# Expert rows moved to SP in quads, expert weights on ScalarE's queue

## The chip, the cores and the metric

The kernel runs on one core of one Trainium2 chip. The metric is the device time of one execution in microseconds (us); before the change it is 1378.42 us, the median of 3 runs (1373.96 to 1380.96).

The engines go by short names in the rows: PE is TensorE (PEld its weight loads), DVE is VectorE, ACT is ScalarE, POOL is GpSimd, SP is SyncE, which here issues DMAs only. A q behind a name stands for the engine's sequencer, which waits, branches and issues DMAs in the order of the program.

## The reference

Two decoder layers over 512 tokens of width 1024, all in float32. Each layer has a first part (input projection, a gated linear recurrence and a latent attention with four heads side by side, output projection, layer norm) and then a mixture of experts, which is where the change lies:

```python
def moe_ffn(x2, router_w, router_bias, w_exp_gate, w_exp_up, w_exp_down):
    expert_idx, gates = route(x2, router_w, router_bias)     # 2 of 16 experts per token
    ...                                                      # rows sorted by expert, padded into blocks
    def expert_block(args):
        xb, e = args
        hb = jax.nn.silu(xb @ w_exp_gate[e]) * (xb @ w_exp_up[e])
        return hb @ w_exp_down[e]
    ...                                                      # weighted sum of a token's two results
    return jax.ops.segment_sum(y_sorted * g_sorted[:, None], tok, num_segments=n_tok)
...
    return layer_norm(DN_ALPHA * x + f.reshape(bsz, seq, d), ln2_g, ln2_b)
```

An expert's gate and up matrices are 1024 x 512 each, its down matrix is 512 x 1024: 4 MB and 2 MB in float32.

## The kernel before

The first part of a layer ends with the layer norm and the routing. Then comes what this text calls a stretch, the expert loop of that layer.

**Rows.** Each expert's rows are padded to whole sub-blocks of 32 rows (`SUB`). How many an expert has stands in `nblk`, which each engine reads into a register, so the loops over sub-blocks have counts known only at run time. GpSimd scatters the 512 tokens twice (once for each chosen expert) into `xbuf` in HBM with eight indirect DMAs (L1424). Sub-blocks 0 to 3 do not come from there: TensorE picks their rows out of `x` with 0/1 matrices (`pick_rows`). All later ones are fetched from `xbuf` into `xg`, which has eight slots of 128 KB (a sub-block's 32 rows laid over 128 partitions, `lanes`). GpSimd copies a slot into `xs` (`take_rows`, L1434), TensorE transposes it (`turn_next`), VectorE copies that to `xt` (L1337).

**Work of a sub-block.** `gate_up` is 32 matmuls (64 records in the trace), ScalarE applies the silu to one half of the result (L937), VectorE multiplies (`hb`, L1327), TensorE transposes `hb` (L684) and VectorE copies it to `ht` (L1344). `down` of a sub-block is run in the next sub-block's turn, behind its `gate_up` and `turn_next`. VectorE copies the result from PSUM into one of eight slots of `yb` (`take_y`, L1313), from where it is stored in `xbuf` over the fetched rows.

**Who issues what.** ScalarE issues fetches and stores of rows. After the silu of every second sub-block it calls `store()` (waits for the scatters, for `yevd`, that is two results copied, and for `yst`, that is all earlier stores landed; then two DMAs) and `fetch()` (waits for `xg_in`, all earlier fetches landed; then two DMAs). SP issues the weights. The ring has three expert slots (`DEEP`) of six transfers of 1 MB (four for gate and up, two for down). Experts 0 and 1 and 2 are loaded ahead of the stretch. From expert 3 on each transfer waits for the slot to be free (`gu_free`, `dn_free`, which TensorE signals by a small transpose, L625) and for the landing of the one issued two before it, so at most two are in flight (L351 to L360). SP also fetches sub-blocks 4 to 7 (L346 to L350).

**End of the stretch.** ScalarE stores the last pair, waits for all landings, and signals `allst` by a small activation (L953). GpSimd then gathers each token's two results (L1461), VectorE adds them with their gates (L1365), and the layer norm ends the layer.

Of the kernel before, what the change touches and what calls it, by code (L numbers as in the profile page):

```python
# [7 lines left out]
I32 = mybir.dt.int32  # L8
# [4 lines left out]
P = 128  # L13
D = 1024
SEQ = 512
DEPTH = 2
# [32 lines left out]
GATE_UP = (0, 2, 1, 3)  # L49
# [55 lines left out]
def build(nc, a, out):  # L105
    with ExitStack() as ctx:
# [47 lines left out]
        xg = at(179, "xg", [P, 8, WIDE])  # L154
        yb = at(187, "yb", [P, 8, WIDE])
        xt = at(195, "xt", [P, 2, LANES, SUB])
        ht = at(196, "ht", [P, 2, 2, SUB])
        sg = at(197, "sg", [P, WIDE])
        hb = at(198, "hb", [P, WIDE])
        choose = at(199, "choose", [P, TT, P])  # L160
        xs = at(203, "xs", [P, WIDE])
# [52 lines left out]
        cnt, nb, cum = (cols(N_EXP) for _ in range(3))  # L214
        pre, first, tmp2, dst = sel, rank, masked, use
        iota = cols(P)
        idx = cols(2 * TT).bitcast(I32)
        nblk = cols(N_EXP).bitcast(I32)
# [8 lines left out]
        def lanes(ap):  # L227
# [10 lines left out]
            rwd lbm lbd cntd gu_free dn_free first_in xrd xgd chosen1 gud yd xcp hbz chain_d mixs_l mixs_m nz lnm lnm_p chosen scd c4d xal  # L238
# [4 lines left out]
        pair_in = [[sem(f"pair_in{r}_{t}") for t in range(PAIRS)] for r in range(DEEP)]  # L243
# [7 lines left out]
                   vd=2 * TT, stdd=2 * TT, lnx=2 * TT, lng=2 * TT, lnb=TT + 1, lnp=TT - 1, lnm=TT + 1, rwd=1, gu_free=N_EXP, dn_free=N_EXP, first_in=64, xrd=4, xgd=3, chosen1=1, hbz=1, lbm=1, lbd=1, cntd=1, lnm_p=TT - 1, x1d=TT, x1e=TT, lg=TT, sgd=TT,  # L251
# [5 lines left out]
        def landed(ly, e, t):  # L257

            return pair_in[e % DEEP][t], 16 * (ly * EXPERTS_IN[e % DEEP] + e // DEEP + 1)
# [33 lines left out]
        with nc.Block() as block:  # L293
            @block.sync
            def _(sp):
# [10 lines left out]
                sp.dma_start(rb[:, :], a["rb"][:, :]).then_inc(init, 16)  # L306
                sp.wait_ge(cst_in, 16)
                for ly in range(DEPTH):
# [18 lines left out]
                    def load(e, pairs):  # L327

                        for t in pairs:
                            first = (DEEP - 1 - e % DEEP) * RING + 2 * t  # L330
                            sp.dma_start(ring[:, first:first + 2, :], a["we"][ly, e, t].rearrange("p (c n) -> p c n", c=2)).then_inc(pair_in[e % DEEP][t], 16)

                    sp.wait_ge(*due("pv", HEADS))
                    sp.wait_ge(*due("nrm_l", QT + KT + LT))
                    load(0, GATE_UP)
                    load(0, (4, 5))
                    sp.wait_ge(*due("nrm_l", sum(SQ_GROUPS)))
                    load(1, (4, 5))
# [7 lines left out]
                    for k in range(4, 8):  # L346
                        sp.dma_start(xg[:, k:k + 1, :], lanes(xbuf[k:k + 1])).then_inc(S["first_in"], 16)
                        if k % 2:
                            sp.wait_ge(*due("first_in", 16 * (k - 3)))
                            sp.sem_inc(xg_in, 32)  # L350
                    before = [(DEEP - 1, 4), (DEEP - 1, 5)]  # L351
                    for e in range(DEEP, N_EXP):
                        for t in GATE_UP + (4, 5):
                            if t == GATE_UP[0]:
                                sp.wait_ge(*due("gu_free", e - DEEP + 1))
                            if t == 4:
                                sp.wait_ge(*due("dn_free", e - DEEP + 1))
                            sp.wait_ge(*landed(ly, *before.pop(0)))
                            load(e, (t,))
                            before.append((e, t))  # L360
                    if ly < DEPTH - 1:
                        sp.wait_ge(*due("gu_free", N_EXP - 1))
                        for n in range(RA):
                            sp.dma_start(raw(n), a["wm"][ly + 1, n]).then_inc(pre_in[n], 16)
                    sp.wait_ge(*due("lnb", TT))
                    sp.dma_start(lnbc[:, :, :], a["ln"][ly, 1].partition_broadcast(P)).then_inc(S["ln2_in"], 16)
# [6 lines left out]
            def _(pe):  # L373
# [4 lines left out]
                pe.reg_mov(gc, 1)  # L378
                pe.wait_ge(cst_in, 16)
                for ly in range(DEPTH):  # L380
# [246 lines left out]
                    def gate_up(e):  # L627

                        for k in range(DT):
                            if k % 4 == 0:  # L630
                                pe.wait_ge(*landed(ly, e, k // 4))
                                pe.wait_ge(*landed(ly, e, 2 + k // 4))
                            for j in range(LANES):
                                c0 = k % 2 * F_EXP + j % 2 * WIDE
                                m = nc.tensor.matmul(bank[0][j * SUB:(j + 1) * SUB, 0:WIDE], xt[:, k % 2, k // 2, :], chunk(e, 4 * (1 - j // 2) + k // 2)[:, c0:c0 + WIDE], start=(k == 0), stop=(k == DT - 1))  # L635
                        m.then_inc(S["gud"], 1)

                    def down(e):

                        pe.wait_ge(S["yevd"], gd)  # L640
                        pe.wait_ge(S["hth"], gd)
                        for t in range(FT):
                            if t % 2 == 0:
                                pe.wait_ge(*landed(ly, e, 4 + t // 2))
                            for j in range(LANES):
                                m = nc.tensor.matmul(bank[5][j * SUB:(j + 1) * SUB, 0:WIDE], ht[:, t % 2, t // 2, :], chunk(e, 8 + t)[:, j * WIDE:(j + 1) * WIDE], start=(t == 0), stop=(t == FT - 1))  # L646
# [10 lines left out]
                    for e in range(N_EXP):  # L657
                        blocks = pe.value_load(nblk[0:1, e:e + 1], min_val=1, max_val=SEQ // SUB)
                        with pe.Fori(0, blocks) as b:
                            pe.wait_ge(S["xbl"], gx)  # L660
                            if e:
                                with pe.If(b < 1):
                                    freed("gu_free")
# [24 lines left out]
                    freed("gu_free")  # L688
                    down(N_EXP - 1)
                    freed("dn_free")  # L690
                    pe.reg_add(gx, gx, 1)

            @block.scalar
            def _(act):
                g, gy, xrow, xslot, yrow, yslot, x_goal, y_goal, odd = (act.alloc_register(n) for n in ("a_g", "a_gy", "a_xrow", "a_xslot", "a_yrow", "a_yslot", "a_xgoal", "a_ygoal", "a_odd"))
                act.reg_mov(g, 1)
                act.reg_mov(x_goal, 0)
                act.reg_mov(y_goal, 128)
# [19 lines left out]
                for ly in range(DEPTH):  # L718
# [178 lines left out]
                    def fetch():  # L897

                        act.wait_ge(xg_in, x_goal)
                        for _ in range(2):  # L900
                            act.dma_start(xg[:, bass.ds(act.snap(xslot, min_val=0, max_val=7), 1), :], lanes(xbuf[bass.ds(act.snap(xrow, min_val=0, max_val=MAX_SUBS + 6), 1)])).then_inc(xg_in, 16)  # L901
                            act.reg_add(xrow, xrow, 1)
                            act.reg_add(xslot, xslot, 1)
                        act.reg_add(x_goal, x_goal, 32)
                        act.reg_mod(xslot, xslot, 8)

                    def store():

                        act.wait_ge(scat, 16 * 2 * TT * (ly + 1))
                        act.wait_ge(S["yevd"], gy)  # L910
                        act.wait_ge(yst, y_goal)
                        for _ in range(2):
                            act.dma_start(lanes(xbuf[bass.ds(act.snap(yrow, min_val=0, max_val=MAX_SUBS), 1)]), yb[:, bass.ds(act.snap(yslot, min_val=0, max_val=7), 1), :]).then_inc(yst, 16)  # L913
                            act.reg_add(yrow, yrow, 1)
                            act.reg_add(yslot, yslot, 1)
                        act.reg_add(y_goal, y_goal, 32)
                        act.reg_add(gy, gy, 2)
                        act.reg_mod(yslot, yslot, 8)

                    act.reg_mov(xrow, 8)  # L920
                    act.reg_mov(xslot, 0)
                    act.reg_mov(yrow, 0)
                    act.reg_mov(yslot, 0)
                    act.reg_mov(odd, 0)
                    act.reg_add(gy, g, 2)
                    act.reg_add(x_goal, x_goal, 96)
# [6 lines left out]
                    for e in range(N_EXP):  # L933
                        blocks = act.value_load(nblk[0:1, e:e + 1], min_val=1, max_val=SEQ // SUB)
                        with act.Fori(0, blocks) as b:
                            act.wait_ge(S["gud"], g)
                            nc.scalar.activation(sg[0:2 * SUB, :], bank[0][2 * SUB:P, 0:WIDE], ACT.Silu).then_inc(S["sgs"], 1)  # L937
                            with act.If(act.snap(odd, min_val=0, max_val=1) < 1):
                                if e == 0:
                                    with act.If(b > 0):  # L940
                                        store()
                                        fetch()
                                else:
                                    store()
                                    fetch()
                            act.reg_add(g, g, 1)
                            act.reg_add(odd, odd, 1)
                            act.reg_mod(odd, odd, 2)
                    act.reg_add(gy, g, 0)
                    store()  # L950
                    act.wait_ge(xg_in, x_goal)
                    act.wait_ge(yst, y_goal)
                    nc.scalar.activation(lbias[0:N_EXP, :], lbias[0:N_EXP, :], ACT.Copy).then_inc(S["allst"], 1)  # L953
# [588 lines left out]
```

## Time and profile before

| | before |
|---|---|
| median of 3 runs | 1378.42 us |
| profiled execution | 1377.17 us |
| its span | 1375.4 us |
| granted TensorE clock, mean | 0.899 |
| PE busy | 1097.4 us (80%) |
| DVE busy | 518.4 us (38%) |
| ACT busy | 300.0 us (22%) |
| POOL busy | 139.9 us (10%) |
| weights `ring<-we_in` | 192 transfers of 1024 KB |
| rows `xg<-xbuf`, `xbuf<-yb` | 76 and 80 transfers of 128 KB from ACT, 8 fetches from SP |
| mean DMA rate | 213 GB/s |

Busy time is the union of an engine's instructions, waits and DMA issues left out. The granted clock is the share of its full speed that TensorE was given. The chain of waits is followed back from the last instruction, at each step to what released it; a DMA stands in it from its issue to its landing.

### The profile page before, as it was taken

What the parts mean: (1) busy time and instruction counts of PE and PEld (TensorE: products, weight loads), DVE (VectorE), ACT (ScalarE), POOL (GpSimd) and SP (SyncE); (2) the same over time, 40 slices, a digit from 0 to 9 for tenths busy, and PEclk for the clock granted to TensorE, in tenths of its full rate; (3) what the DMA queues carried; (4) which work ended last, traced back from release to release, by engine and by line L of the source; (5) the groups of instructions that cost most, each with busy time, mean ns of one, the idle gap of its engine ahead of it and who ended that gap; (6) DMA issues with size and microseconds to landing.
All of it is one profiled execution on the core that took longest, in us unless ns stands there. A gap on an engine that the chain in (4) does not pass through costs nothing.

```text
span 1375.4 us, 27801 instructions
## 1 busy us (share of the span) xinstructions
PE 1097.4 (80%) x10740; PEld 716.0 (52%) x10740; DVE 518.4 (38%) x1013; ACT 300.0 (22%) x503; POOL 139.9 (10%) x154
## 2 busy tenths in 40 slices
PE   7999989998757868877189999899877678788660
PEld 6876657854423434434077866677544334344330
DVE  5376574831111111111853756758211111111127
ACT  4236553310000000000332465533100000000001
POOL 1200000020000000000711000000200000000017
PEclk9999999999878879989589999999988888989795
DMA  9522126569988988753412220266698988878614
GB/s 367 198 75 74 45 92 242 214 264 308 324 296 311 313 280 312 278 194 131 183 62 92 77 77 31 92 244 269 245 308 308 316 304 296 290 271 302 214 50 172
DMA packets 68966, 293.04 MB, mean 213 GB/s; under 512 B 6288, under 2 KB 27536, under 8 KB 43792
## 3 DMA queue, kind: packets, MB, share of 16 engines
q1 hardware_dynamic: 43680, 254.64, 51.6%
q10 hardware_dynamic: 20592, 20.45, 4.5%
q0 software_dynamic: 4608, 16.78, 3.2%
q8 instruction: 57, 0.93, 0.3%
q14 instruction: 29, 0.24, 0.0%
HBM read 263.54 MB, written 28.31 MB: 212 GB/s over the span
## 4 chain that ended last, share of the span: by engine, by line
DMA 36%; PE 34%; issue 11%; DVE 9%; ACTq 6%; ACT 2%; POOL 1%; POOLq 0%; SPq 0%; DVEq 0%
DMA xg<-xbuf 31%; PE bank L385 7%; PE bank L387 7%; PE bank L386 6%; PE bank L635 6%; ACTq L901 3%; DMA xbuf<-yb 2%; PE bank L646 2%; DVE x L1365 2%; ACTq L913 2%; PE bank L495 1%; DMA xbuf<-x,small 1%; DMA yg<-xbuf,small 1%; PE bank L487 1%; PE bank L486 1%
## 5 line engine op out<-in xcount | busy, mean ns | idle before, releaser
L635 PE MATMUL bank<-ring,xt 128*32 128x256 f32 x5120 | 344.5, 428 | 8.8 <-issue 6.0
L635 PEld LDWEIGHTS bank<-ring,xt 128*32 128x32 f32 x5120 | 186.3, 123 | 141.8 <-issue 64.4
L1327 DVE TENSOR_TENSOR hb<-bank,sg 64x256 f32<-64x256 f32 x80 | 33.3, 417 | 563.6 <-ACT sg L937 563.6
L937 ACT ACTIVATE sg<-bank 64x256 f32<-64x256 f32 x80 | 30.4, 380 | 691.6 <-DMA xg<-xbuf 281.1
L646 PE MATMUL bank<-ring,ht 128*32 128x256 f32 x2560 | 154.7, 382 | 0.7 <-DVE yb L1313 0.7
L684 PE MATMUL bank<-cst,hb 128*128 128x128 f32 x160 | 40.0, 337 | 141.1 <-DVE hb L1327 141.1
L385 PE MATMUL bank<-xt_hi,hi_a 128*128 128x512 f32 x272 | 107.7, 396 | 3.0 <-DVE xt_lo L992 3.0
L386 PE MATMUL bank<-xt_lo,hi_a 128*128 128x512 f32 x272 | 106.4, 391 | 0.0
L387 PE MATMUL bank<-xt_hi,lo_a 128*128 128x512 f32 x272 | 106.4, 391 | 0.0
L646 PEld LDWEIGHTS bank<-ring,ht 128*32 128x32 f32 x2560 | 75.4, 109 | 54.9 <-issue 13.1
L684 PEld LDWEIGHTS bank<-cst,hb 128*128 128x128 f32 x160 | 18.0, 157 | 164.8 <-DVE hb L1327 155.0
L1434 POOL COPY xs<-xg 128x256 f32 x78 | 31.2, 400 | 665.9 <-PE bank L616 571.5
L726 ACT ACTIVATE hi_a<-raw_a 128x1024 fp32r<-128x1024 f32 (+1 forms) x62 | 61.6, 999 | 109.2 <-PE bank L387 109.2
L1007 DVE TENSOR_TENSOR lo_a<-raw_a,hi_a 128x1024 fp32r<-128x1024 f32 (+1 forms) x62 | 71.3, 1152 | 18.2 <-ACT hi_a L726 18.2
L385 PE MATMUL bank<-hi_a,n_hi 128*128 128x512 f32 x144 | 60.3, 419 | 1.7 <-ACT v L770 1.7
L385 PEld LDWEIGHTS bank<-xt_hi,hi_a 128*128 128x128 f32 x272 | 51.4, 189 | 14.8 <-DVE lo_a L985 2.1
L386 PEld LDWEIGHTS bank<-xt_lo,hi_a 128*128 128x128 f32 x272 | 51.5, 189 | 11.0 <-issue 0.5
L387 PE MATMUL bank<-hi_a,n_lo 128*128 128x512 f32 x144 | 57.2, 397 | 0.0
L386 PE MATMUL bank<-lo_a,n_hi 128*128 128x512 f32 x144 | 57.1, 397 | 0.0
L387 PEld LDWEIGHTS bank<-xt_hi,lo_a 128*128 128x128 f32 x272 | 51.4, 189 | 10.8
L1313 DVE COPY yb<-bank 128x256 f32 x80 | 33.2, 415 | 49.6 <-PE bank L646 49.6
L394 PE MATMUL bank<-cst,x 128*128 128x128 f32 x64 | 13.4, 387 | 47.2 <-POOL x L1414 38.0
(225 smaller groups left out, 1393.4 us busy)
## 6 DMA issues: line engine op xcount, KB each, us to landing
ring<-we_in SPq DMA_DIRECT2D x192, 1024.0 KB, 7.4
raw_a<-wm_in SPq DMA_DIRECT2D x54, 512.0 KB, 3.6
xbuf<-yb ACTq DMA_DIRECT2D x80, 128.0 KB
xg<-xbuf ACTq DMA_DIRECT2D x76, 128.0 KB
xbuf<-cst SPq DMA_DIRECT2D x14, 512.0 KB, 8.0
raw_a<-wm_in SPq DMA_DIRECT2D x16, 384.0 KB, 3.0
lnbc<-ln_in SPq DMA_DIRECT2D x4, 1024.0 KB, 7.8
x<-x_in SPq DMA_DIRECT2D x4, 512.0 KB, 6.5
```

Of the source, the lines that this page charges most:

```text
L385: nc.tensor.matmul(o, wh, mh, start=first, stop=False)
L386: nc.tensor.matmul(o, wh, ml, start=False, stop=False)
L387: return nc.tensor.matmul(o, wl, mh, start=False, stop=last)
L635: m = nc.tensor.matmul(bank[0][j * SUB:(j + 1) * SUB, 0:WIDE], xt[:, k % 2, k // 2, :], chunk(e, 4 * (1 - j // 2) + k // 2)[:, c0:c0 + WID ...
L646: m = nc.tensor.matmul(bank[5][j * SUB:(j + 1) * SUB, 0:WIDE], ht[:, t % 2, t // 2, :], chunk(e, 8 + t)[:, j * WIDE:(j + 1) * WIDE], start ...
L684: m = nc.tensor.transpose(bank[4][:, c * P:(c + 1) * P], hb[:, c * P:(c + 1) * P], ident)
L726: nc.scalar.activation(hi(n % RA)[:, 0:w], raw(n % RA)[:, 0:w], ACT.Copy).then_inc(S["a_hi"], 1)
L901: act.dma_start(xg[:, bass.ds(act.snap(xslot, min_val=0, max_val=7), 1), :], lanes(xbuf[bass.ds(act.snap(xrow, min_val=0, max_val=MAX_SUBS ...
L1007: nc.vector.tensor_tensor(lo(n % RA)[:, 0:w], raw(n % RA)[:, 0:w], f(hi(n % RA)[:, 0:w]), ALU.subtract).then_inc(S["a_lo"], 1)
L1313: nc.vector.tensor_copy(yb[:, bass.ds(dve.snap(yslot, min_val=0, max_val=7), 1), :].rearrange("p o n -> p (o n)"), bank[5][:, 0:WIDE]).the ...
L1327: nc.vector.tensor_tensor(hb[0:2 * SUB, :], bank[0][0:2 * SUB, 0:WIDE], sg[0:2 * SUB, :], ALU.mult).then_inc(S["hbd"], 1)
L1434: nc.gpsimd.tensor_copy(xs[:, :], xg[:, bass.ds(pool.snap(slot, min_val=0, max_val=7), 1), :].rearrange("p o n -> p (o n)")).then_inc(S["x ...
```

## The change

- Rows are moved by SP now, four sub-blocks (`QUAD`) at a time: `fetch_quad` waits until GpSimd has copied the slots that it overwrites (`xcp`) and the fetches before have landed, `store_quad` until four more results are copied and the stores before have landed. `xg` has twelve slots instead of eight. SP reads the number of sub-blocks from a new element of `nblk`, loops over the whole quads, and ends with a store for a remainder that always runs. It signals `allst` itself.
- Weights of experts 3 to 15 are issued by ScalarE at the end of an expert's sub-blocks, each expert in two DMAs: 4 MB for gate and up, 2 MB for down. Nothing limits how many are in flight but the three ring slots. `gu_free` is gone, as the silu tells ScalarE that `gate_up` is through.
- Expert 2's weights are issued by SP after the scatters have landed and the second quad's four fetches (sub-blocks 4 to 7) are issued.
- The load of the second layer norm's parameters moves ahead of the stretch; the first chunks of the next layer's weights are issued by ScalarE.
- TensorE waits once for gate and up of an expert and once for down.

```diff
+        xg = at(179, "xg", [P, 3 * QUAD, WIDE])
+        yb = at(191, "yb", [P, 2 * QUAD, WIDE])
...
+        def load(eng, which, ly, e):
+
+            first, pairs = (0, range(0, 4)) if which is gu_in else (8, range(4, 6))
+            first += (DEEP - 1 - e % DEEP) * RING
+            dst = ring[:, first:first + 2 * len(pairs), :].rearrange("p (t c) n -> p t (c n)", c=2)
+            eng.dma_start(dst, a["we"][ly, e, pairs[0]:pairs[-1] + 1].rearrange("t p n -> p t n")).then_inc(which[e % DEEP], 16)
...
                     sp.wait_ge(*due("opd", 2 + TT))
-                    load(1, GATE_UP)
-                    load(2, GATE_UP)
-                    load(2, (4, 5))
+                    load(sp, gu_in, ly, 1)
+                    sp.wait_ge(*due("lnb", TT))
+                    sp.dma_start(lnbc[:, :, :], a["ln"][ly, 1].partition_broadcast(P)).then_inc(S["ln2_in"], 16)
+
+                    def fetch_quad():
+
+                        sp.wait_ge(S["xcp"], taken)
+                        sp.wait_ge(xg_in, x_goal)
+                        for _ in range(QUAD):
+                            fetch(bass.ds(sp.snap(xrow, min_val=0, max_val=MAX_SUBS + 3), 1), bass.ds(sp.snap(slot, min_val=0, max_val=3 * QUAD - 1), 1))
+                            sp.reg_add(xrow, xrow, 1)
+                            sp.reg_add(slot, slot, 1)
...
+                    def store_quad():
+
+                        sp.wait_ge(S["yevd"], gy)
+                        sp.wait_ge(yst, y_goal)
+                        for _ in range(QUAD):
+                            sp.dma_start(lanes(xbuf[bass.ds(sp.snap(yrow, min_val=0, max_val=MAX_SUBS + 3), 1)]), yb[:, bass.ds(sp.snap(yslot, min_val=0, max_val=2 * QUAD - 1), 1), :]).then_inc(yst, 16)
...
                     sp.wait_ge(scat, 16 * 2 * TT * (ly + 1))
                     sp.wait_ge(*due("xgd", 3))
...
+                    for k in range(QUAD, 2 * QUAD):
+                        fetch(slice(k, k + 1), slice(k, k + 1))
+                    load(sp, gu_in, ly, 2)
+                    load(sp, dn_in, ly, 2)
...
+                    with sp.Fori(1, sp.snap(whole, min_val=N_EXP // QUAD, max_val=MAX_SUBS // QUAD)):
+                        fetch_quad()
+                        sp.reg_add(gy, gy, QUAD)
+                        store_quad()
+                    sp.reg_add(gy, gy, QUAD)
+                    store_quad()
+                    sp.reg_add(gy, base, 0)
+                    store_quad()
+                    sp.wait_ge(yst, y_goal)
+                    sp.sem_inc(S["allst"], 1)
...
                     def gate_up(e):
 
+                        pe.wait_ge(*landed(gu_in, ly, e))
                         for k in range(DT):
-                            if k % 4 == 0:
-                                pe.wait_ge(*landed(ly, e, k // 4))
-                                pe.wait_ge(*landed(ly, e, 2 + k // 4))
...
                             nc.scalar.activation(sg[0:2 * SUB, :], bank[0][2 * SUB:P, 0:WIDE], ACT.Silu).then_inc(S["sgs"], 1)
-                            with act.If(act.snap(odd, min_val=0, max_val=1) < 1):
-                                if e == 0:
-                                    with act.If(b > 0):
-                                        store()
-                                        fetch()
-                                else:
-                                    store()
-                                    fetch()
                             act.reg_add(g, g, 1)
...
+                        if e + DEEP < N_EXP:
+                            load(act, gu_in, ly, e + DEEP)
+                        if e and e + DEEP - 1 < N_EXP:
+                            act.wait_ge(*due("dn_free", e))
+                            load(act, dn_in, ly, e + DEEP - 1)
+                        if e == N_EXP - 2 and ly < DEPTH - 1:
+                            for n in range(RA):
+                                act.dma_start(raw(n), a["wm"][ly + 1, n]).then_inc(pre_in[n], 16)
```

## Rows read from the trace of the kernel before

**Rows 1.** Windows, line 1327 alone: bounds, length, busy and count, clock, DMA share, GB/s.

```profile
279.00:648.00 369.00, 16.66 (x40) 0.88 0.78 275
962.00:1332.00 370.00, 16.67 (x40) 0.88 0.77 269
```

**Rows 2.** The page, chain that ended last, by engine and by line.

```profile
DMA 36%; PE 34%; issue 11%; DVE 9%; ACTq 6%; ACT 2%; POOL 1%; POOLq 0%; SPq 0%; DVEq 0%
DMA xg<-xbuf 31%; PE bank L385 7%; PE bank L387 7%; PE bank L386 6%; PE bank L635 6%; ACTq L901 3%; DMA xbuf<-yb 2%; PE bank L646 2%; DVE x L1365 2%; ACTq L913 2%; PE bank L495 1%; DMA xbuf<-x,small 1%; DMA yg<-xbuf,small 1%; PE bank L487 1%; PE bank L486 1%
```

**Rows 3.** Waits, whole span: us in total, times, longest.

```profile
ACT sg L937 <- DMA xg<-xbuf: 281.1, 26, 15.3
PE bank L684 <- DVE hb L1327: 141.1, 38, 9.1
ACT sg L937 <- DMA xbuf<-yb: 112.6, 10, 16.4
...
SPq L331 <- DMA ring<-we_in: 302.0, 96, 5.5
```

**Rows 4.** Chain of waits, 320 to 384: start, us, what.

```profile
320.80 1.16 ACTq L913
...
324.35 20.66 DMA xg<-xbuf
...
346.19 16.66 DMA xg<-xbuf
...
364.03 19.14 DMA xg<-xbuf
```

**Rows 5.** Timeline of TensorE, around 290 and 349: start, us, what.

```profile
289.47 3.66 PE L635 MATMUL bank<-ring,xt 128*32 128x256 f32 x64 [0.62 <-DVE xt L1337]
...
295.66 3.66 PE L635 MATMUL bank<-ring,xt 128*32 128x256 f32 x64
...
349.59 0.22 PE L625 MATMUL bank<-cst 32*32 32x32 f32 x1 [0.56 <-issue]
349.74 2.79 PE L635 MATMUL bank<-ring,xt 128*32 128x256 f32 x24
```

**Rows 6.** Chain of waits, start of layer 0's stretch.

```profile
287.63 7.98 DMA xbuf<-x,small
295.62 0.74 SPq L347
296.41 3.99 DMA xg<-xbuf
...
300.50 0.55 SPq L347
301.09 4.54 DMA xg<-xbuf
...
311.15 6.55 PE bank L635 x64
```

**Rows 7.** Windows, all engines: PE, PEld, DVE, ACT, POOL busy, clock, DMA share, GB/s.

```profile
262.00:279.00 17.00, 15.59 (x151) 13.01 (x149) 14.67 (x52) 4.35 (x9) 0.71 (x2) 1.00 1.01 423
...
297.00:300.00 3.00, 3.00 (x54) 1.64 (x50) 0.13 (x1) 0.38 (x1) 0.00 (x0) 1.00 0.25 87
308.00:312.00 4.00, 1.52 (x16) 0.80 (x19) 1.27 (x4) 0.38 (x1) 0.00 (x0) 0.78 1.02 417
350.00:490.00 140.00, 99.92 (x1410) 51.84 (x1402) 18.26 (x54) 5.33 (x14) 5.61 (x14) 0.84 0.89 308
```

**Rows 8.** Line 331, issues within 305:502 and within 255:263.

```profile
L331 SPq DMA_DIRECT2D ring<-we_in x54: 327/328/432, 305.8 to 501.6; - x54
...
L331 SPq DMA_DIRECT2D ring<-we_in x10: 328/436/1364, 256.2 to 261.0; - x10
```

**Rows 9.** Chain of waits, end of layer 0's stretch.

```profile
647.42 0.43 DVE yb L1313
...
648.10 0.63 ACTq L913
...
649.10 4.01 DMA xbuf<-yb
...
653.66 0.99 POOL yg L1461
```

More of the change, by code:

```diff
@@ L242, in build @@
         raw_in = [sem(f"raw_in{i}") for i in range(RA)]
-        pair_in = [[sem(f"pair_in{r}_{t}") for t in range(PAIRS)] for r in range(DEEP)]
+        gu_in, dn_in = ([sem(f"{n}{r}") for r in range(DEEP)] for n in ("gu_in", "dn_in"))
         gath = [sem(f"gath{i}") for i in range(TT)]
@@ L255, in build, with landed @@
         EXPERTS_IN = [len(range(r, N_EXP, DEEP)) for r in range(DEEP)]
-        def landed(ly, e, t):
-            return pair_in[e % DEEP][t], 16 * (ly * EXPERTS_IN[e % DEEP] + e // DEEP + 1)
+        def landed(which, ly, e):
+            return which[e % DEEP], 16 * (ly * EXPERTS_IN[e % DEEP] + e // DEEP + 1)
+        def load(eng, which, ly, e):
[3 more added lines that the diff above has]
+            eng.dma_start(dst, a["we"][ly, e, pairs[0]:pairs[-1] + 1].rearrange("t p n -> p t n")).then_inc(which[e % DEEP], 16)
         def layer(ly):
@@ L306, in _ @@
                 sp.dma_start(rb[:, :], a["rb"][:, :]).then_inc(init, 16)
+                whole, x_goal, y_goal, taken, gy, slot, xrow, yslot, yrow = (sp.alloc_register(n) for n in ("s_whole", "s_xgoal", "s_ygoal", "s_taken", "s_gy", "s_slot", "s_xrow", "s_yslot", "s_yrow"))
+                base, next_taken = sp.alloc_register("s_base"), sp.alloc_register("s_next")
+                sp.reg_mov(x_goal, 0)
+                sp.reg_mov(y_goal, 2 * LAND)
+                sp.reg_mov(taken, 2)
+                sp.reg_mov(gy, 1)
                 sp.wait_ge(cst_in, 16)
@@ L324, in _ @@
                     sp.dma_start(lnbc[:, :, :], a["ln"][ly, 0].partition_broadcast(P)).then_inc(S["ln1_in"], 16)
[L327 to L331, printed above, removed]
                     sp.wait_ge(*due("pv", HEADS))
                     sp.wait_ge(*due("nrm_l", QT + KT + LT))
-                    load(0, GATE_UP)
@@ new lines, in _, with fetch @@
+                    sp.wait_ge(*due("lnb", TT))
+                    sp.dma_start(lnbc[:, :, :], a["ln"][ly, 1].partition_broadcast(P)).then_inc(S["ln2_in"], 16)
+                    def fetch(v, at_slot):
+                        sp.dma_start(xg[:, at_slot, :], lanes(xbuf[v])).then_inc(xg_in, 16)
+                    def fetch_quad():
[5 more added lines that the diff above has]
+                            sp.reg_add(slot, slot, 1)
+                        sp.reg_mod(slot, slot, 3 * QUAD)
+                        sp.reg_add(x_goal, x_goal, LAND)
+                        sp.reg_add(taken, taken, QUAD)
@@ L344, in _ @@
+                    sp.wait_ge(*due("nbd", 1))
+                    subs = sp.value_load(nblk[0:1, N_EXP:N_EXP + 1], min_val=N_EXP, max_val=MAX_SUBS)
+                    sp.reg_alu(whole, subs, 2, ALU.logical_shift_right)
+                    sp.reg_add(base, gy, subs)
                     sp.wait_ge(scat, 16 * 2 * TT * (ly + 1))
                     sp.wait_ge(*due("xgd", 3))
[L346 to L360, printed above, removed]
@@ new lines, in _ @@
+                    load(sp, gu_in, ly, 2)
+                    load(sp, dn_in, ly, 2)
+                    sp.reg_add(x_goal, x_goal, 2 * LAND)
+                    sp.reg_add(next_taken, taken, subs)
+                    for r, first in ((slot, 2 * QUAD), (xrow, 2 * QUAD), (yslot, 0), (yrow, 0)):
+                        sp.reg_mov(r, first)
+                    with sp.Fori(1, sp.snap(whole, min_val=N_EXP // QUAD, max_val=MAX_SUBS // QUAD)):
+                        fetch_quad()
+                        sp.reg_add(gy, gy, QUAD)
+                        store_quad()
@@ L896, in _ @@
                         sigmoid(i)
[L897 to L926, printed above, removed]
                     act.wait_ge(*due("xrd", 1))
```

97 lines of the change are left out of this document (43 added, 54 removed).

## The prediction

> **What bounds the kernel now.** I read the page first, then the waits, the chain of waits through one expert stretch, the DMA share by windows, and last the start and the end of a stretch. A stretch is one layer's expert loop: 40 sub-blocks of 32 rows, 369 us in layer 0 and 370 us in layer 1 [rows 1], so 739 of the 1375.4 us of the span. The rest is not touched, apart from the hand-over at both ends.
>
> On the page the largest item of the chain is no engine: the fetch of rows into `xg` holds 31% of the span, and all DMAs 36% [rows 2]. The waits say who stands still for it. ScalarE waited 281.1 us for the fetches and 112.6 us for the stores of result rows before it could run the silu of the next sub-block, and through `hb` TensorE stood still for 141.1 us [rows 3]. That is the place the reader should look at: the silu of a sub-block needs nothing of these transfers, but ScalarE issues both, and waits in order. The chain shows the rhythm: fetch pair after fetch pair, 16.7 to 20.9 us each, two sub-blocks per pair [rows 4]. A sub-block that nothing holds takes 6.2 us (gate-and-up starts at 289.47 and 295.66) [rows 5], so two need 12.4 us, and the pairs need 18 to 22.
>
> Why does a pair take so long? With nothing beside it a pair lands 4.0 to 4.5 us after its issue [rows 6]; beside the weights the chain's fetches take 16.7 us and more. The windows give the rates: weights alone 423 GB/s at a full share, rows alone 87 GB/s, and in 308 to 312, with a fetch and two weight transfers in flight, 417 GB/s, which is nearly the rate of weights alone, so that rows get next to nothing [rows 7]. In mid-stretch the share is 0.89 and the rate 308 GB/s [rows 7]. SP keeps only two weight transfers of 1 MB in flight and waits 302.0 us for landings [rows 3]. So three things are close together: the row chain, the DMA engines (0.89 full), and far below them TensorE.
>
> **What is removed.** ScalarE's waits on transfers. TensorE's 141.1 us of idle time behind `hb` is what that can give at most, 70 us a layer. What is late next is the DMA. Weights of one expert are 6.29 MB; 54 transfers were issued from 305.8 to 501.6 [rows 8], nine experts at 21.8 us. At the mid-stretch rate scaled to a full share, 308/0.89 = 346 GB/s, one expert with its 2.5 sub-blocks of rows (0.66 MB) costs 6.95/346 = 20.1 us. TensorE needs 2.5 x 6.2 = 15.5 us for it. So the DMA bounds the new kernel, not TensorE, and a clean overlap would gain only 1.7 us an expert and the time at the end of the stretch in which transfers are now held back by TensorE.
>
> **The start.** Now the first three experts' weights are in before the rows; after, two. The scatter's last landing stays at 295.6, since its eight issues, and not the weights beside them, set its length (the last one is issued at 287.63) [rows 6]. Then SP issues four fetches and the third expert's 6 MB, about 298. Sub-blocks 4 to 7 have their rows 3 to 5 us later. But the next quad (8 to 11) is queued on SP behind those 6 MB, while ScalarE puts the fourth expert's weights and more on its own queue, at 299 and at each expert's end. I let rows and weights compete as rows 7 show it, with weights nearly always first. TensorE can free and request weights up to its sub-block 7, where it stops for quad 2; at 2.5 sub-blocks an expert that is the end of expert 3 at most. Requested by then: experts 2 to 5 and gate-up of 6, 4.67 x 6.29 MB = 29.4 MB, at 423 GB/s 69.5 us, so until 367.5. Quad 2 lands about 369 and sub-block 8 starts at about 371, where it starts at 349.7 now [rows 5]: 21 us late. Bounds: no delay at all (rows get their turn), and 30 us (rows wholly behind, and a further transfer ahead of them).
>
> **The middle, sub-blocks 8 to 39.** TensorE needs 32 x 6.2 = 198 us. A quad has 1.6 experts of weights, 10.1 MB or 23.8 us at 423 GB/s, and eight row transfers of 128 KB, 1.05 MB or 12.1 us at 87 GB/s. How much of the rows passes beside the weights no row shows directly. Four row transfers (store pair, fetch pair) took from 320.80 to 345.0 [rows 4], 22 GB/s, with weights throttled; without the throttle I take half of it, 11 GB/s, as an estimate between next to nothing and 22. In 23.8 us that moves 0.26 MB, and the remaining three quarters take 9.0 us after: 32.8 us a quad. TensorE's 24.8 us are 8.0 us shorter, so eight quads lose 64 us. Back come one quad's worth that is banked while the ring is full at 371 (8 us), and the last 1.5 quads, when no weights are left to load (12 us). Restarting after a stall costs TensorE's clock: a gate-and-up is 3.66 us at the high clock and 6.55 us after a stall [rows 5, 6]; for three such restarts about 7 us. Sum: 371 + 198 + 64 - 8 - 12 + 7 + 2 (last down) = 622, against the last copy to `yb` at 647.42 now [rows 9]. 25 us gained. Bounds per quad: 31 us (rows at 22 GB/s beside weights: 0.52 MB, 6.1 us after, 29.9, and some loss) to 36 us (nothing beside them).
>
> **The end.** Now from the last copy to the first gather: 647.42 to 653.66, 6.2 us, two stores issued 1.0 us apart and landed 4.01 us after the second [rows 9]. After: both layers have 40 sub-blocks [rows 1], divisible by four, so the loop's last full quad is stored, and then the line for a remainder stores four more slots that nobody needs. It waits for the first four to land. Each quad: four issues, 3.0 us, and 4.0 us landing; two of them and the hand-over 0.6 + 7.0 + 7.3 + 0.7, about 16 us. 10 us more a layer. Bounds 6 (SP issues closer together; its static ones take 0.55 us [rows 6]) to 12.
>
> **Edits costed at nothing.** ScalarE issues the weights: a 1 MB issue took 0.33 us, with ten queued 1.36 at most [rows 8]; for 4 MB in one I take 0.5, at most 4 x 1.36 = 5.4 us an issue. It hides because TensorE's next gate-and-up has still to run; behind it on ScalarE only the next silu waits. ScalarE's new wait for `dn_free` has the same silu behind it, and TensorE signals it within the sub-block. One wait for 4 MB instead of two halves delays a starved gate-and-up by 2 MB, 5 us, but the DMA goes on working, so none in the sum and 5 at the bound. The second layer norm's 1 MB moves ahead of the scatters, 2.5 us of DMA at 423 GB/s where the weights have left a hole: 0 to 2.5. The dropped marker transposes (0.22 us each [rows 5]) and the extra VectorE sum: under 3 us either way.
>
> **A rule weighed against this.** Rows 7 show 417 GB/s with both queues at work, rows almost standing. The Trainium skill, DMA: Bandwidth & Descriptors, section Queues, rings and completion order, says that each DMA engine goes round its queues packet by packet, which would give rows a regular turn; the first rival below has that mechanism and its price. In 308 to 312 the trace does not agree, in mid-stretch it does in part. Its section Issuing engines are not separate DMA queues says that issuing from another engine saves only the issuer's time; by that rule the swap of SP and ACT itself is worth nothing, and the gain is only in the waits that leave ScalarE; no run here has the swap alone.
>
> **Sum.** Both stretches have the same length now, so the same for both: 2 x (25 - 10) = 30 us. The profiled execution took 1377.17 us, 1.8 us more than its span and 1.3 below the median of 1378.42. Forecast 1377 - 30 = 1347 us.
>
> **Rivals.**
> First, rows get their turn (0.24): no delay at the start, one expert each 20.1 us. Fourteen experts from 298: 579; TensorE then has some four sub-blocks and a down, 27 us, last copy at 606, 41 us early. 2 x (41 - 10) = 62: 1315 us. For it: in mid-stretch rows do advance at 22 GB/s. Against: the 417 GB/s.
> Second, slower (0.27): rows starve behind weights that nothing throttles. Place: SP's queue, quad by quad, with TensorE stopped at the row copy or at a full `yb`. The throttle of two transfers is what now leaves gaps for rows. Price: with 36 us a quad less the same corrections the middle ends 25.6 us later, 648, so nothing is gained there and 2 x 10 us of ends are lost, 1397 us. It decides from about 34.7 us a quad, where the 15 us a layer are gone. For it: rows 7; against: a stalled TensorE requests no weights, so rows then have the DMA alone.
> Third, it evens out (0.10): about 1377; ScalarE's waits were only a sign of a DMA that is 0.89 full.
> Main case 0.39, its own range 1328 to 1368.
>
> **How the numbers follow.** 0.5%, 7 us, is what a measurement of this kernel can tell from no change. Faster: the main case, the first rival and little else, 0.61. Same: 0.12. Slower: 0.27. Range 1305 to 1402: down to the first rival with a shorter end, up past the second.
>
> **What would show it.** Right: ScalarE's waits on `xg` and `xbuf` are gone, replaced by short ones on gate-and-up; the DMA share is above 0.93 in mid-stretch; TensorE waits for `xs` (POOL on the fetch) or for `yb`; sub-block 8 starts 10 to 30 us late; 15 us from last copy to first gather. Wrong: TensorE waits for nothing but weights, or ScalarE stands at its own issues, or mid-stretch DMA share falls.

## The result: 0.5% slower

The changed kernel takes 1386.04 us, the median of 11 runs (1381.92 to 1389.53), against 1378.97 us before (11 runs). The ratio is 1.0048, 95% interval 1.0030 to 1.0066: some 7 us slower, where 30 us faster was forecast. That is small: the prediction took 0.5%, 7 us, as what can just be told from no change. The profiled execution took 1384.60 us, its span is 1382.0 us (before: 1377.17 and 1375.4).

The page of the changed kernel, chain that ended last:

```profile
PE 41%; DMA 21%; SPq 13%; issue 10%; DVE 7%; another core or an unknown queue 3%; ACT 2%; POOL 2%; POOLq 0%; DVEq 0%; ACTq 0%
DMA xg<-xbuf 13%; PE bank L672 8%; PE bank L424 7%; PE bank L426 7%; PE bank L425 6%; SPq L356 6%; SPq L375 6%; PE bank L682 6%; DMA ring<-we_in 4%; DVE x L1361 2%; DMA xbuf<-yb 1%; PE bank L534 1%; PE bank L655 1%; DMA yg<-xbuf,small 1%
```

The fetch of rows fell from 31% of the chain to 13% [rows 2], but SP's own issues of row transfers (L356 fetches, L375 stores) are in it with 12% now. Its waits:

```profile
ACT sg L938 <- PE bank L672: 674.3, 80, 41.9
...
POOL xs L1432 <- DMA xg<-xbuf: 325.1, 19, 45.3
...
PE bank L655 <- POOL xs L1432: 143.7, 9, 34.3
...
DVE yb L1309 <- DMA xbuf<-yb: 28.4, 4, 19.8
...
PE bank L672 <- DMA ring<-we_in: 21.9, 2, 11.2
```

ScalarE waits for nothing but the gate-and-up now, as intended. TensorE's idle time has moved and grown: 141.1 us behind `hb` in 38 pieces of at most 9.1 us [rows 3] became 143.7 us behind `xs` in 9 pieces of up to 34.3 us, which wait for the same rows, and it waits 21.9 us for weights besides. Against this, its busy time fell from 1097.4 to 1055.3 us: with fewer and longer stops a matmul of gate-and-up took 385 ns in the mean instead of 428.

Where the 6.6 us of span came from, from the first gate-and-up to the last copy to `yb`, and from there to the first gather:

| | before | after | forecast change | measured |
|---|---|---|---|---|
| layer 0, first gate-and-up to last copy | 368.4 us | 364.2 us | -25 | -4.2 |
| layer 0, to the first gather | 5.8 us | 17.4 us | +10 | +11.6 |
| layer 1, first gate-and-up to last copy | 369.4 us | 357.0 us | -25 | -12.4 |
| layer 1, to the first gather | 5.9 us | 17.0 us | +10 | +11.1 |

The start of layer 0, timeline of SP (start, us from the first issue to the end of the last, line, count), and TensorE's timeline:

```profile
292.44 2.59 SPq L356 DMA_DIRECT2D xg<-xbuf  x4
295.08 1.22 SPq L268 DMA_DIRECT2D ring<-we_in  x2
301.61 36.03 SPq L356 DMA_DIRECT2D xg<-xbuf  x4
338.22 39.82 SPq L375 DMA_DIRECT2D xbuf<-yb  x4
378.79 5.50 SPq L356 DMA_DIRECT2D xg<-xbuf  x4
```

```profile
340.20 3.66 PE L672 MATMUL bank<-ring,xt 128*32 128x256 f32 x64
378.14 0.69 PE L655 MATMUL bank<-cst,xs 128*128 128x128 f32 x2 [34.28 <-POOL xs L1432]
378.76 3.42 PE L682 MATMUL bank<-ring,ht 128*32 128x256 f32 x32
382.11 0.44 PE L717 MATMUL bank<-cst,hb 128*128 128x128 f32 x2
382.48 3.66 PE L672 MATMUL bank<-ring,xt 128*32 128x256 f32 x64
```

Four fetches that take 2.59 us to issue on an idle DMA take 36.03 us behind the weights: the issue itself stands. TensorE reaches sub-block 7 at 340.20, stands 34.28 us for the third quad, and starts sub-block 8 at 382.48, not at 349.7 [rows 5]. The windows (columns as in rows 7) show what the DMA did meanwhile:

```profile
301.00:326.00 25.00, 13.74 (x187) 7.44 (x187) 2.52 (x8) 0.76 (x2) 1.17 (x3) 0.73 1.01 419
...
335.00:365.00 30.00, 8.86 (x149) 4.68 (x141) 1.80 (x5) 0.76 (x2) 0.00 (x0) 0.71 1.02 380
380.00:400.00 20.00, 20.00 (x313) 10.57 (x309) 4.12 (x12) 1.14 (x3) 1.20 (x3) 0.95 0.28 92
...
347.00:597.00 250.00, 180.09 (x2751) 95.13 (x2755) 38.21 (x110) 10.26 (x27) 11.21 (x28) 0.85 0.76 297
```

And the same mid-stretch of the kernel before:

```profile
347.00:597.00 250.00, 185.83 (x2620) 97.37 (x2620) 35.32 (x104) 9.89 (x26) 10.41 (x26) 0.85 0.86 301
```

Until 326 only weights move (419 GB/s; the rows are behind expert 2's 6 MB on SP's queue). Then rows creep beside ScalarE's weights and the total falls to 380. From 380 the ring is full, TensorE runs, and rows move alone at 92 GB/s, 97 in 380 to 390, at a share of 0.28: rows alone moved no faster than 99 GB/s in any window that I read, so a low share need not mean that much is left for them. Whether the DMA engines or the one queue of the rows set that rate, no run tells. Over mid-stretch the share fell from 0.86 to 0.76 and the rate from 301 to 297 GB/s: the change moved no more bytes than before.

### The profile page after: what moved, and what is told of

Its sections match the earlier page's. It is cut to its first block, busy times and chain, and to the rows that moved or that the text cites. A ratio compares the mean times of both kernels' runs of the same rounds, so it can differ in the third digit from the quotient of the medians.

```text
span 1382.0 us, 27123 instructions
## 1 busy us (share of the span) xinstructions
PE 1055.3 (76%) x10708; PEld 694.0 (50%) x10708; DVE 521.4 (38%) x1017; ACT 299.5 (22%) x501; POOL 138.2 (10%) x154
## 4 chain that ended last, share of the span: by engine, by line
PE 41%; DMA 21%; SPq 13%; issue 10%; DVE 7%; another core or an unknown queue 3%; ACT 2%; POOL 2%; POOLq 0%; DVEq 0%; ACTq 0%
DMA xg<-xbuf 13%; PE bank L672 8%; PE bank L424 7%; PE bank L426 7%; PE bank L425 6%; SPq L356 6%; SPq L375 6%; PE bank L682 6%; DMA ring<-we_in 4%; DVE x L1361 2%; DMA xbuf<-yb 1%; PE bank L534 1%; PE bank L655 1%; DMA yg<-xbuf,small 1%
## 5 line engine op out<-in xcount | busy, mean ns | idle before, releaser
L672 PE MATMUL bank<-ring,xt 128*32 128x256 f32 x5120 | 298.0, 385 | 27.6 <-DMA ring<-we_in 21.9
L672 PEld LDWEIGHTS bank<-ring,xt 128*32 128x32 f32 x5120 | 162.6, 111 | 139.0 <-issue 42.7
L682 PE MATMUL bank<-ring,ht 128*32 128x256 f32 x2560 | 169.6, 410 | 16.3 <-DVE yb L1309 16.3
L655 PE MATMUL bank<-cst,xs 128*128 128x128 f32 x156 | 36.4, 318 | 143.7 <-POOL xs L1432 143.7
L682 PEld LDWEIGHTS bank<-ring,ht 128*32 128x32 f32 x2560 | 80.4, 116 | 80.1 <-issue 27.2
L655 PEld LDWEIGHTS bank<-cst,xs 128*128 128x128 f32 x156 | 16.4, 147 | 176.4 <-POOL xs L1432 148.0
L1333 DVE COPY xt<-bank 128x256 f32<-128x256 f32 x80 | 32.7, 408 | 141.6 <-PE bank L655 141.6
L424 PEld LDWEIGHTS bank<-xt_hi,hi_a 128*128 128x128 f32 x272 | 51.4, 189 | 14.9 <-DVE lo_a L979 2.4
## 6 DMA issues: line engine op xcount, KB each, us to landing
ring<-we_in ACTq DMA_DIRECT2D x26, 2048.0 KB, 22.9
ring<-we_in SPq DMA_DIRECT2D x6, 2048.0 KB, 17.4
```

The lines of the kernel that those rows point to most:

```text
L424: nc.tensor.matmul(o, wh, mh, start=first, stop=False)
L655: m = nc.tensor.transpose(bank[2][:, c * P:(c + 1) * P], rows[:, c * P:(c + 1) * P], ident)
```

## The experiments

The theory after the comparison: (1) weights and rows share one DMA limit that the kernel before had nearly reached; a row packet of 1 KB costs over half the time of a weight packet of 8 KB (85 of them per us at 87 GB/s, 52 at 423); (2) beside queued weights rows get a small fixed rate, so unthrottled weights let rows pass only when TensorE has stopped; (3) the spare store costs its time at both ends; (4) the third quad is late because of what stands ahead of it on SP's queue. The rivals are that the quads on SP are too slow as such, or that the throttle of before only cost bandwidth.

**No spare store.**

```diff
                     sp.reg_add(gy, base, 0)
-                    store_quad()
+                    sp.reg_add(rest, subs, 0)
+                    sp.reg_mod(rest, rest, QUAD)
+                    with sp.If(sp.snap(rest, min_val=0, max_val=QUAD - 1) > 0):
+                        store_quad()
...
-                    dve.reg_alu(y_goal, y_k, 2, ALU.logical_shift_right)
-                    dve.reg_add(y_goal, y_goal, 1)
+                    dve.reg_add(y_goal, y_k, QUAD - 1)
+                    dve.reg_alu(y_goal, y_goal, 2, ALU.logical_shift_right)
```

> The changed kernel, but the store of four more slots at a stretch's end runs only where sub-blocks remain after the last whole quad (none here). My theory of the ends: each spare store costs its four issues and a landing, so from the last copy to yb to the first gather it takes 9 to 10 us instead of 17.4 and 17.1, and the time falls by 15 to 16 us, to about 1370. Rival: the end is set by the first of the two quads or by the gathers themselves, and less than 4 us go.

Measured: 1374.61 us, ratio to the kernel before 0.9939 (0.9915 to 0.9964), where the changed kernel had 1.0048: 15 us. From the last copy to the first gather it is 9.1 and 9.2 us. Chain of waits of the changed kernel, then of this one, at layer 0's end:

```profile
642.66 0.43 DVE yb L1309
...
646.26 5.03 DMA xbuf<-yb
...
654.50 5.09 DMA xbuf<-yb
...
660.51 0.98 POOL yg L1457
```

```profile
649.46 0.44 DVE yb L1312
653.05 5.04 DMA xbuf<-yb
659.01 0.99 POOL yg L1460
```

One landing of 5.04 us instead of two, one behind the other. The two ends give back 16 us of 23 us. Of the remaining 3 us each, some 2 us are four issues after the last copy in place of one, and 1 us is the landing, 5.0 us against 4.0 [rows 9].

**Expert 2's weights early.**

```diff
                     load(sp, gu_in, ly, 1)
+                    load(sp, gu_in, ly, 2)
+                    load(sp, dn_in, ly, 2)
...
                         fetch(slice(k, k + 1), slice(k, k + 1))
-                    load(sp, gu_in, ly, 2)
-                    load(sp, dn_in, ly, 2)
```

> The changed kernel with expert 2's weights loaded where the kernel before loads them, ahead of the scatters, instead of on SP's queue between the second and the third quad. Theory: the late start of sub-block 8 (382.5 in layer 0) comes from those 6 MB standing ahead of the third quad on SP's queue; it goes back to 350 to 360, and the time falls by 10 to 40 us, to 1346 to 1376. Rival: rows starve behind ScalarE's weights anyway, sub-block 8 stays after 375, and the time stays within 5 us.

Measured: 1366.02 us, ratio 0.9916 (0.9882 to 0.9950). Sub-block 8 starts at 354.33 (timeline of TensorE below), but a stall of the same kind comes four sub-blocks later: sub-block 11 starts at 374.1 and 12 at 402.4.

```profile
354.33 3.66 PE L672 MATMUL bank<-ring,xt 128*32 128x256 f32 x64
```

Counted from each kernel's first silu, 31 us are won at sub-block 8 in layer 0, and 12 us are left at its last copy. So (4) holds for where the first stall stands, and (2) makes the next one.

**Both edits.**

> Both edits together on the changed kernel: expert 2's weights ahead of the scatters, and no spare store. If the two costs are independent, as the theory has it, the gains add: 20 us and 12 us off 1386, about 1352. Rival: the end hides behind something else once the start is earlier; above 1360.

Measured: 1349.46 us, ratio 0.9779 (0.9751 to 0.9807). The gains add, and this kernel beats both: 2.2% under the kernel before (37 us by the ratios, 15 and 18 by one edit each), with TensorE's wait at `xs` at 120.2 us.

**The kernel before with another throttle.** SP's wait for the landing two transfers before, taken away:

```diff
-                            sp.wait_ge(*landed(ly, *before.pop(0)))
+                            before.pop(0)
```

> The kernel before, without SP's wait for the landing of the weight transfer issued two before: the three ring slots alone limit what is in flight. Theory (rows move at some 11 packets of 1 KB per us while weights are queued, and catch up only in gaps): the pairs of row transfers take longer while an expert's 6 MB are in flight, DMA share rises above 0.9 in mid-stretch, yet the time does not fall; 1380 to 1400. Rival (the throttle only cost bandwidth): faster, 1340 to 1365.

and one and three in flight, by the start of the list:

```diff
-                    before = [(DEEP - 1, 4), (DEEP - 1, 5)]
+                    before = [(DEEP - 1, 5)]
```

```diff
-                    before = [(DEEP - 1, 4), (DEEP - 1, 5)]
+                    before = [(DEEP - 1, 3), (DEEP - 1, 4), (DEEP - 1, 5)]
```

> The kernel before with one weight transfer in flight instead of two. Theory: rows pass in the gaps, so ScalarE's wait for the fetches falls well under 281 us, but a transfer's fixed latency of some 2 us per 1 MB is now open, an expert takes 26 us and more instead of 21.8, so 1400 to 1460 with TensorE waiting for the ring. Rival: rows alone bound the kernel, faster than 1370.

> The kernel before with three weight transfers in flight. Theory: fewer gaps for rows than with two, more than without a throttle (1442): 1390 to 1425, ScalarE waiting for fetches between 281 and 456 us. Rival: two already left no gaps, so no difference from 1380.

| in flight | time | ScalarE waits for fetches | TensorE waits for the ring |
|---|---|---|---|
| one (one run) | 1598.07 us | 182.9 us | 316.8 us |
| two (before) | 1379 to 1382 us | 281.1 us | none |
| three (one run) | 1425.76 us | 397.9 us | none |
| the ring's slots alone | 1442.38 us, ratio 1.0452 (1.0398 to 1.0506) | 455.9 us | none |

The waits, with one and with three in flight and without a throttle, and mid-stretch without a throttle (columns as in rows 7):

```profile
PE bank L635 <- DMA ring<-we_in: 316.8, 48, 11.1
ACT sg L937 <- DMA xg<-xbuf: 182.9, 24, 8.4
```

```profile
ACT sg L937 <- DMA xg<-xbuf: 397.9, 32, 25.7
```

```profile
ACT sg L937 <- DMA xg<-xbuf: 455.9, 36, 25.4
347.00:597.00 250.00, 181.54 (x2527) 96.91 (x2520) 34.04 (x100) 9.51 (x25) 10.01 (x25) 0.84 0.67 263
```

More weights in flight, longer waits for rows, in four steps, and the throttle's rival falls. But two of my numbers missed. Without a throttle the time is 42 us above the range that I gave, and the share in mid-stretch fell to 0.67, where I expected over 0.9. So a full DMA is not what holds this kernel in mid-stretch. A reading that fits is that weights and rows follow one another: while ScalarE and TensorE stand for rows, no new weights are asked for. That rows get a small rate beside weights is shown; that the DMA is then full is not. With one in flight I was 140 us low: 1 MB then costs 4.8 us from issue to issue (400.2, 405.0, 409.8), against 2.5 us at 423 GB/s.

**Row transfers of half the width** (as many packets, half the bytes; half of each row is left out, in the stores too; one run).

```diff
-                        sp.dma_start(xg[:, at_slot, :], lanes(xbuf[v])).then_inc(xg_in, 16)
+                        sp.dma_start(xg[:, at_slot, 0:WIDE // 2], lanes(xbuf[v])[:, :, 0:WIDE // 2]).then_inc(xg_in, 16)
```

> The changed kernel with every row transfer (fetches by SP and stores) cut to half its width: as many packets, each of 512 bytes instead of 1 KB; half of each row's columns is left out (and zeroed once by GpSimd, which shifts the start by 1 to 2 us). Theory (a row packet gets its turn once per so many weight packets, whatever its size): packets per us beside weights stay at 10 to 12, TensorE's stalls in layer 0 stay, last copy within 10 us of 643. Rival (rows are limited by bytes): the stalls halve and the last copy of layer 0 comes before 620.

Measured: 1315.08 us; last copy of layer 0 at 610.2, so the outcome is the rival's, while the packet rate beside weights stays near what I expected (11.6 per us). Issues of stores that stand behind weights, changed kernel and half width:

```profile
L375 SPq DMA_DIRECT2D xbuf<-yb x4: 4261/11418/11475, 338.2 to 373.8; - x4
```

```profile
L375 SPq DMA_DIRECT2D xbuf<-yb x4: 6701/10186/10419, 333.5 to 365.6; - x4
```

11.4 us for 128 packets of 1 KB, 10.2 us for 128 of 512 bytes. So most of a transfer's time beside weights is per packet, but not what it takes from the weights: they move at 399 GB/s beside the shorter packets and at 369 beside the longer (window 335 to 365 below, 405 against 380 GB/s in total, split by the packets' sizes). And once the ring is full, a transfer of half the bytes is through sooner, at 59 GB/s (second line) in 1.1 us instead of 1.4.

```profile
335.00:365.00 30.00, 5.08 (x87) 2.61 (x79) 1.11 (x4) 0.38 (x1) 0.00 (x0) 0.66 1.02 405
376.00:382.00 6.00, 6.00 (x101) 3.19 (x97) 1.39 (x4) 0.38 (x1) 0.40 (x1) 1.00 0.20 59
```

**A quarter of the packets** (one lane of four; the rest of the rows is left out, in the stores too; one run).

```diff
-                        sp.dma_start(xg[:, at_slot, :], lanes(xbuf[v])).then_inc(xg_in, 16)
+                        sp.dma_start(xg[0:SUB, at_slot, :], lanes(xbuf[v])[0:1]).then_inc(xg_in, 16)
```

> The changed kernel with each row transfer cut to one of its four lanes: 32 packets of 1 KB instead of 128, on 32 partitions; the other three quarters of the rows are left out (zeroed once, which shifts the start by 2 us). Theory (weights and rows take turns on a DMA that was already at its limit, an expert costing 14.9 us of weights plus 1.5 us for each of its row transfers): TensorE's waits for xs and ScalarE's nearly vanish, the last copy of layer 0 comes at 540 to 565 instead of 643, the time is 1200 to 1240. Rival (the waits come from SP's order of fetches and stores or from quads as such): last copy after 600.

**Rows alone** (experts 3 to 15 use the first three experts' weights again, none is loaded; one run).

```diff
-                        if e + DEEP < N_EXP:
-                            load(act, gu_in, ly, e + DEEP)
...
-                            load(act, dn_in, ly, e + DEEP - 1)
```

> The changed kernel without the weights of experts 3 to 15: the first three experts' weights are used again in their place, and all rows are moved. Theory: rows alone need 12.1 us a quad, TensorE 25, so TensorE sets the time; sub-block 8 starts at about 333 to 345, last copy of layer 0 at 535 to 550, SP's issues near 1 us each. Rival (SP's quads, one at a time behind their landings, are too slow by themselves): last copy after 570.

Measured: 1174.50 us and 1176.52 us, the last copy of layer 0 at 551.1 and 547.8. The first is 26 us under the range that I gave, though its last copy is inside it. (Layer 1 has 39 sub-blocks in both, since its rows differ.) Window 310 to 500 of each:

```profile
310.00:500.00 190.00, 179.23 (x2858) 97.26 (x2854) 39.19 (x114) 10.67 (x28) 11.27 (x28) 0.99 1.00 404
```

```profile
310.00:500.00 190.00, 183.09 (x2917) 99.24 (x2913) 39.84 (x116) 11.03 (x29) 11.62 (x29) 0.99 0.17 58
```

TensorE runs almost without a stop in both, at a granted clock of 0.99. All weights with few row packets are no bound (404 GB/s), and all rows without weights are none, on the same SP program with the same quads. Together they cost 92 to 95 us in layer 0. So the rival "quads on SP are too slow as such" falls, and the cost comes from weights and rows being there together. How much of it is a full DMA and how much is order these two runs don't divide: 13 experts of weights and 76 row transfers, priced alone, are 194 + 114 = 308 us (an estimate from 423 and 87 GB/s), which from 298 on ends at 606, and the last copy came at 643.

**Weights in three steps**, on top of both edits: 2 MB at an expert's end, the other 2 MB of gate and up after the next expert's first silu.

```diff
+                            if e and e + DEEP - 1 < N_EXP:
+                                with act.If(b < 1):
+                                    load(act, gu_in, ly, e + DEEP - 1, (1,))
                         if e + DEEP < N_EXP:
-                            load(act, gu_in, ly, e + DEEP)
+                            load(act, gu_in, ly, e + DEEP, (0,))
```

> The kernel with both edits, and each expert's weights asked for in three steps instead of two: 2 MB of gate and up at the end of an expert, the other 2 MB after the next expert's first silu, down's 2 MB where they were. Theory (rows advance in gaps between weights): shorter bursts leave gaps earlier, TensorE's waits for xs fall from some 145 us to under 110, the time is 1325 to 1345. Rival: the DMA's total work or the late second half bounds it, 1350 or more.

Measured: 1349.54 us, ratio 0.9780 (0.9751 to 0.9809), no better than both edits alone (1349.46), with 132.4 us at `xs`. The rival holds. A reason that fits: while TensorE runs it frees an expert every 15.5 us and those 6.29 MB take 14.9 us of DMA at 423 GB/s, so weights leave hardly a gap however they are cut.

## Why the prediction was wrong

**The step that failed is the price of a quad in the middle: 0.26 MB of rows were to pass beside the weights at no cost to them.** That made 23.8 + 9.0 = 32.8 us a quad, with weights at 423 GB/s all the while. The windows after say that it is not free. In 335 to 365, beside rows at 10.6 to 11.5 GB/s, weights moved at 369 GB/s, 0.87 of their rate alone: the share 0.13 that they lost is what the rows would take at 87 GB/s. This was while fetches landed. While stores landed, in 434 to 458, it was far less:

```profile
434.00:458.00 24.00, 14.96 (x243) 7.90 (x235) 2.13 (x6) 1.14 (x3) 0.80 (x2) 0.91 1.01 423
```

Here 412 of the 423 GB/s are weights beside rows at 12, so they lost only 0.03. (The landings in the trace tell the two apart: fetches at 341, 353, 366 and 377, stores at 430, 441, 452 and 463. It is so again and again, 360 to 385 GB/s of weights beside fetches, 395 to 416 beside stores; why, no run tells.) As an estimate from these, the weights lose 0.08 in the mean, 1.9 us a quad, 15 us over eight quads. Measured from the gate-and-up of sub-block 8 to the last copy, the middle took 260.6 us in layer 0 and 268.9 in layer 1, where 622 - 371 = 251 was forecast: 10 and 18 us more. To add all rows at 87 GB/s, 35.9 us a quad, would make it 25 us more, which is too much. So of the 37 us between forecast and result some 28 are the middle of both layers, 9 the start (12 too late in layer 0, 3 earlier than forecast in layer 1) and 3 the ends.

How near the limit the kernels ran, as weights' rate over 423 plus rows' rate over 87, from the packets' sizes in 347 to 597: before 0.65 + 0.31 = 0.96, after 0.63 + 0.34 = 0.97, both edits 0.63 + 0.34, but 0.87 with three in flight and 0.86 without a throttle. So by this sum the kernel before had little room there. The prediction did see that the DMA would bound the kernel. Its 346 GB/s from a share of 0.89 entered only the first rival, at 20.1 us an expert, where the changed kernel took 20.8 and 21.4 (sub-blocks 8 to 36 by the silu, layers 0 and 1).

**The start.** Forecast: sub-block 8 at 371, 21 us late. Measured 382.5, 33 us late, in layer 0: the mechanism was right, and the transfers ahead were the ones counted, but its size was short, although the scatters landed 3 us earlier than forecast (SP's first fetch is at 292.4). Part is the same term (from 335 on weights at 369, not 423 GB/s), part is that of the last one's sixteen landings twelve came by 373.9 and four only at 379.8 to 380.3; the third quad's rows were there at 377.5. In layer 1 sub-block 8 was 18.5 us late, counted from the first silu, near the forecast, but for a further reason. There, which was not foreseen, ScalarE issued expert 3's weights at 983.4, ahead of SP's fetches of sub-blocks 4 to 7, so that already the second quad crept, and expert 2's weights after it:

```profile
1014.11 0.69 PE L655 MATMUL bank<-cst,xs 128*128 128x128 f32 x2 [18.37 <-POOL xs L1432]
1014.74 3.64 PE L682 MATMUL bank<-ring,ht 128*32 128x256 f32 x32
1018.31 0.69 PE L717 MATMUL bank<-cst,hb 128*128 128x128 f32 x2
1029.70 2.79 PE L672 MATMUL bank<-ring,xt 128*32 128x256 f32 x24 [10.70 <-DMA ring<-we_in]
```

**The end.** 10 us a layer forecast, 11.6 and 11.1 measured; the mechanism was right, a little short because a quad's landing took 5.0 us, not 4.0, and the cause is shown by its removal.

**The signs.** Of those that the prediction named, ScalarE's waits, TensorE's waits for `xs` and the end came. The DMA share did not: over 0.93 was to show that it was right, a fall that it was wrong, and it fell from 0.86 to 0.76. Rows alone at 97 GB/s show a share of 0.27 to 0.28, and 372 to 378, where the last landings are awaited, one of 0.30: the prediction had no such stretches in its middle.

**ScalarE's issues.** At most 0.86 us for a 4 MB or 2 MB transfer; costing them at nothing was right. What I did not cost is SP's: a row transfer's issue stood up to 22.9 us.

**Rivals.** The second one had the right end (rows starve behind weights that nothing throttles), and put the time at 1397 with 36 us a quad, which is too much as said. The third (1377, nothing gained by taking the waits off ScalarE) came nearest to the time, but only because the stretches gained 4 and 12 us and the ends lost 23. The first has its mechanism denied in 335 to 365: a turn for rows as regular as for weights would pass a 128-packet transfer in the time of as many weight packets, 2.5 us by 419 GB/s, where it took 11.4. The Trainium skill, DMA: Bandwidth & Descriptors, section Queues, rings and completion order, has each DMA engine take turns between its queues packet by packet, with 9 to 17 descriptors in a typical packet. If a packet were what the trace lists as one, 10.3 row packets to 45 weight packets per us in 335 to 365 would not agree with it; how the trace's packets are grouped no run here shows, so the rule is not decided by it. I gave the sides 0.61 and 0.27; the two rates in rows 7, added and not overlapped, would have given the second rival's 1397 instead of 1347, against 1386 measured.

## What to carry to other kernels

Where two kinds of transfers share the DMA, price each by its own rate alone and add; do not divide the mixed rate by the busy share. Here the sum was 0.96 to 0.97 in mid-stretch of the kernel before and after, 1.00 beside fetches and 1.11 beside stores, so it is a guide to some 10%. Taking waits off an engine gains only what the next resource has free, and a throttle on bulk transfers can be what lets the small ones through: with one, two, three and unlimited in flight the kernel before took 1598, 1379, 1426 and 1442 us. No run here tries a throttle on the changed kernel. A store "for a remainder" that always runs behind a landing costs its whole latency on the path.

## What the runs showed of the hardware

- Row packets of 1 KB moved at 10.6 to 12 GB/s beside queued 8 KB weight packets of another queue, and at 87 to 99 GB/s alone; weights at 419 to 423 GB/s alone, 369 beside fetches of rows and 412 beside stores. Halving the packet's bytes shortened a 128-packet transfer beside weights only from 11.4 to 10.2 us.
- A DMA issue on SP stood while the row transfers before it on its queue crept: 11.4 us per transfer of 128 packets, 22.9 us at most, 0.57 us when they passed. Ten weight transfers of 1 MB had been queued in 6 us [rows 8].
- In the changed kernel, from 372 to 378, with weights and rows both still outstanding, the DMA moved 124 GB/s at a share of 0.30. The landings show what was awaited: each weight transfer has sixteen, and of the last one's twelve had come by 373.9 and four came at 379.8 to 380.3. Other weight transfers with rows beside them also end with four landings 4 to 7 us behind the twelve (at 362, 374, 470, 596, 603 and 608). I take them for four of the sixteen DMA engines, which fits a share near a quarter; why they lag is open.
